# Running the short sample tile before the last prompt tile in a fused decoder-layer kernel

## The diff under test

The order of the tiles becomes 0, 1, 2, 4, 3. As the sample overwrites `aext`, the last 30 rows of tile 2 are kept in a new tile `atail` until tile 3 takes them. The sample's rows of the gates overwrite half of `gbc`, so two copies restore it from the other half. The sample's eight state outputs move from the end of its F to the start of its B. The norm of tile 2's MLP input no longer starts ahead of the sample's A1. `T_PE` goes from 22 to 20, so that 11 taps of tiles 1 to 3 are on VectorE instead of 9.

```diff
-T_PE = 22
+T_PE = 20
...
+        atail = sb("atail", [128, NCH, HC], BF16); atB = [Buf(f"at{c}") for c in range(NCH)]
...
-        for ti_ in range(1, NTILES):
+        ORDER = [0, 1, 2, 4, 3]
+        for ti_ in ORDER[1:]:
             plan += plan_A(ti_ == 4) + plan_F() + plan_B(ti_ == 4)
...
             def phase_A2():
+                if last_prompt:
+                    for j in range(NCH):
+                        S.op("pool", lambda e, j=j: e.tensor_copy(out=aext[:, j, 0:HC], in_=atail[:, j, :]),
+                             reads=[atB[j]], writes=[aB[j]])
...
                 if not sample and not last_prompt:
                     for j in range(NCH):
...
+                        if ti == 2:
+                            S.op("pool", lambda e, j=j: e.tensor_copy(out=atail[:, j, :], in_=aext[:, j, L:L + HC]),
+                                 reads=[aB[j]], writes=[atB[j]])
+                        else:
...
             def phase_B():
...
+                if sample:
+                    for t in range(LS):
+                        fm_rows_out(a32, a32B, NS, ncs.rearrange("(n j) d -> n j d", j=HC)[:, HC - LS + t, :],
+                                    ("o", "ncs1", t), col0=t * NS)
+                        fm_rows_out(u32, u32B, NS, nps.rearrange("(n j) d -> n j d", j=HP)[:, HP - LS + t, :],
+                                    ("o", "nps1", t), col0=t * NS)
...
+                if sample:
+                    S.op("sp", lambda e: e.dma_start(out=gbc[0:64, 0, :], in_=gbc[64:128, 0, :]),
+                         reads=[gbcB[0]], writes=[gbcB[0]], dma_key=("grs", 0))
                 n2_ = norm2()
-                if not last_prompt:
+                if not no_early_norm2[0]:
                     next(n2_)
...
             def F_gen():
...
                 if sample:
-                    for t in range(LS):
-                        fm_rows_out(a32, ...)
-                        fm_rows_out(u32, ...)
+                    S.op("sp", lambda e: e.dma_start(out=gbc[0:64, 1, :], in_=gbc[64:128, 1, :]),
+                         reads=[gbcB[1]], writes=[gbcB[1]], dma_key=("grs", 1))
                 yield
...
-        for ti in range(NTILES - 2):
-            tiles[ti][5][0] = tiles[ti + 1][0]
-        for ti in range(NTILES - 1):
+        for i_, ti in enumerate(ORDER[:-1]):
+            nxt = ORDER[i_ + 1]
+            if nxt != 4:
+                tiles[ti][5][0] = tiles[nxt][0]
+            else:
+                tiles[ti][10][0] = True
             tiles[ti][7][0] = True
-            tiles[ti + 1][8][0] = (lambda ti=ti: tiles[ti][7][0])
+            tiles[nxt][8][0] = (lambda ti=ti: tiles[ti][7][0])
...
-        for ti in range(1, NTILES):
-            if ti == NTILES - 1:
+        for i_ in range(1, NTILES):
+            ti, prev = ORDER[i_], ORDER[i_ - 1]
+            if ti == 4:
                 drain(tiles[ti][0]())
             tiles[ti][1]()
             cg = tiles[ti][2]()
-            fg_ = tiles[ti - 1][4]()
+            fg_ = tiles[prev][4]()
...
-        drain(tiles[NTILES - 1][4]())
+        drain(tiles[ORDER[-1]][4]())
```

## The program it belongs to

```python
def _layer(x, c, conv_hist, pool_hist, ...):
    mod = (silu(c) @ w_ada + b_ada)              # sh1, sc1, g1, sh2, sc2, g2
    h = _rms(x) * (1.0 + sc1) + sh1
    a_val, a_gate, u, ga, gb = split(h @ w_in)
    a = a_val * sigmoid(a_gate)
    a_ext = concatenate([conv_hist, a])          # 30 rows of history
    conv = depthwise_conv(a_ext, conv_w) + conv_b    # 31 taps along the sequence
    o_a = silu(layer_norm(conv)) @ w_conv_out
    u_ext = concatenate([pool_hist, u])          # 15 rows of history
    pooled = [window means of 2, 4, 8, 16 rows of u_ext, less u, by channel group]
    o_b = ((pooled @ pool_mix) * pool_scale) @ w_pool_out
    m = sigmoid(ga) * o_a + sigmoid(gb) * o_b
    x = x + g1 * (m @ w_out)
    h2 = _rms(x) * (1.0 + sc2) + sh2
    x = x + g2 * (square(relu(h2 @ w_ff1)) @ w_ff2)
    return x, a_ext[-30:], u_ext[-15:]           # then y = _rms(x) * final_g
```

## The kernel as it stood

| what | us |
|---|---|
| time, median of 2 runs | 1751.89 (1750.49 to 1753.28) |
| profiled execution, its own time | 1765.65 |
| its span, slowest core (2) | 1764.0 |
| spans of the 8 cores | 1716.0 to 1764.0 |
| TensorE busy | 1317.9 (75%) |
| VectorE busy | 740.9 (42%) |
| ScalarE busy | 514.4 (29%) |
| GpSimd busy | 290.7 (16%) |

### One profiled run, no edit

One profiled execution on the slowest core, in us unless ns is written; L12 is line 12 of the kernel. 1 busy time (PEld: TensorE's weight loads), 2 busy tenths in 40 slices (PEclk: granted clock), 3 DMA queues, 4 the chain that ended last, 5 costly groups with the idle time before them and its releaser, 6 DMA issues.

```text
span 1764.0 us, 31791 instructions; the slowest of 8 cores (1716.0 to 1764.0 us)
## 1 busy us (share of the span) xinstructions
PE 1317.9 (75%) x7670; PEld 733.1 (42%) x7760; DVE 740.9 (42%) x1957; ACT 514.4 (29%) x922; POOL 290.7 (16%) x399
## 2 busy tenths in 40 slices
PE   1599575788998554968998545989996794799256
PEld 1344223334457222434476222444583333458244
DVE  1159413527921234518921415449426341283210
ACT  1300222223530225122520224233503313550322
POOL 1100410030012520210022500200026001302100
PEclk9988677798998787988998777989998886799668
DMA  9890599394599784382589470542764336543566
GB/s 160 136 175 9 120 164 171 67 178 84 85 156 151 208 150 113 96 165 52 90 163 196 174 215 1 167 120 37 215 181 150 142 110 162 192 159 129 210 241 208
DMA packets 122780, 251.39 MB, mean 143 GB/s; under 512 B 4841, under 2 KB 98153, under 8 KB 106039
## 3 DMA queue, kind: packets, MB, share of 16 engines
q0 software_dynamic: 94448, 79.17, 33.9%
q1 hardware_dynamic: 23383, 152.87, 24.5%
q10 hardware_dynamic: 4768, 17.30, 3.0%
HBM read 285.06 MB, written 45.86 MB: 188 GB/s over the span
## 4 chain that ended last, share of the span: by engine, by line
PE 61%; DMA 19%; ACT 6%; DVE 6%; issue 4%; POOL 2%; ACTq 0%; SPq 0%; POOLq 0%; DVEq 0%
PE ps L986 12%; PE ps L1004 12%; PE ps L773 10%; PE ps L843 7%; DMA ring<-w_in 4%; DMA stg<-xp 4%; PE ps L874 4%; DMA ring<-wscr 4%; PE ps L931 3%; DMA ring<-w_f 3%; PE ps L741 3%; PE ps L947 3%; PE ps L737 3%; DMA ring<-w_ada 3%; ACT stg L511 1%
## 5 line engine op out<-in xcount | busy, mean ns | idle before, releaser
L1004 PE MATMUL ps<-ring,r2f 128*128 128x256 bf16 (+1 forms) x2176 | 249.0, 279 | 21.4 <-DMA ring<-w_f 16.7
L986 PE MATMUL ps<-s_t,ring 128*128 128x512 bf16 (+1 forms) x1259 | 235.3, 349 | 11.5 <-DMA ring<-wscr 7.8
L1004 PEld LDWEIGHTS ps<-ring,r2f 128*128 128x128 bf16 (+1 forms) x2176 | 218.3, 101 | 52.4 <-issue 24.4
L843 PE MATMUL ps<-h,ring 128*128 128x512 bf16 (+1 forms) x631 | 133.7, 378 | 112.5 <-DMA ring<-w_in 45.3
L795 DVE SCALAR_TENSOR_TENSOR cf<-aext,cw,cf 128x64 f32<-128x64 bf16 (+1 forms) x456 | 193.2, 498 | 0.0
L773 PE MATMUL ps<-aext,dgp 128*128 128x512 bf16 x759 | 184.7, 406 | 9.6 <-DVE dgp L770 8.5
L770 DVE TENSOR_SCALAR dgp<-identb,cw 128x128 bf16<-128x128 bf16 x776 | 171.6, 254 | 10.8 <-PE ps L773 8.5
L986 PEld LDWEIGHTS ps<-s_t,ring 128*128 128x128 bf16 x1280 | 113.3, 103 | 132.7 <-issue 12.6
L494 ACT ACTIVATE stg<-xres 128x1024 f32<-128x1024 f32 (+1 forms) x34 | 35.9, 1056 | 429.9 <-POOL xres L1014 252.6
L1011 DVE TENSOR_TENSOR tmp<-ps,gbc 128x256 f32<-128x256 f32 (+1 forms) x68 | 28.8, 424 | 278.6 <-PE ps L1004 274.9
L843 PEld LDWEIGHTS ps<-h,ring 128*128 128x128 bf16 x640 | 59.1, 107 | 186.3 <-issue 144.6
(11 more groups left out here) (117 smaller groups left out, 1427.7 us busy)
## 6 DMA issues: line engine op xcount, KB each, us to landing
ring<-wscr SPq DMA_DIRECT2D x97, 1024.0 KB, 6.5
wscr<-ring SPq DMA_DIRECT2D x32, 1024.0 KB, 8.1
ring<-w_f POOLq DMA_DIRECT2D x32, 1024.0 KB, 15.0
ring<-w_in POOLq DMA_DIRECT2D x19, 1024.0 KB, 15.3
ring<-w_ada POOLq DMA_DIRECT2D x12, 1024.0 KB, 22.4
stg<-xp ACTq DMA_DIRECT2D x16, 512.0 KB, 9.7
xres<-xp ACTq DMA_DIRECT2D x16, 512.0 KB, 6.7
yp<-stg SPq DMA_DIRECT2D x16, 512.0 KB, 4.3
```

Of the source, the lines that this page charges most:

```text
L843: S.op("pe", lambda e, jj=jj, k=k, pq=pq, slotX=slotX: e.matmul(pq[:, 0:NT], lhsT=slotX[:, k * 512 + jj * 128:k * 512 + (jj + 1) * 128], r ...
L986: S.op("pe", lambda e, jj=jj, k=k, pf=pf, slotF=slotF: e.matmul(pf[:, 0:NT], lhsT=slotF[:, k * 512 + jj * 128:k * 512 + (jj + 1) * 128], r ...
L1004: S.op("pe", lambda e, q=q, k=k, kk=kk, pw=pw, slotW=slotW: e.matmul(pw[0:R, 0:256], lhsT=r2f[:, k * 512 + q * 128:k * 512 + q * 128 + R], ...
```

## Expected

Prompt tiles were taken as bound by TensorE in F and by TensorE, VectorE and weights in turn in B, the sample by weights. Terms summed to +12 us, about +3 with smaller costs; forecast 1755 us, range 1728 to 1785.

## Timing with the edit

The edit cost 0.77% of the run time.

The changed kernel took 1762.63 us (median of 39 runs) where the kernel before took 1750.15 us beside it: the ratio is 1.0077, with a 95% interval of 1.0060 to 1.0094. It is slower by about 13 us, within the 2% that was called no change, and inside the forecast range. In some executions of either kernel four cores or all eight run at a lower clock and take longer; the ratio leaves these out, the medians don't.

What follows compares the result with a forecast made beforehand.

Steps and rivals of the forecast that it cites:

- forecast of no change: Whole kernel: a time within 2% of the kernel before, 1755 us; chance 0.81, against faster 0.09 and slower 0.10.
- Tile 3's VectorE taps lose their cover: B of tile 3 needs 66 us of VectorE taps, now hidden only by the sample's F (44 us): about +20 us.
- State rows ahead of the sample's weight loads: Sample's B: eight state-row outputs stand ahead of it on the queue of its weight loads, +12 us there.
- Two taps fewer on TensorE: Tiles 1 to 3: 16 matmuls fewer a tile, 3.5 us in each, about 10 us less.
- Tile 3's input norm moves into the sample's B: From B of tile 2 into the sample's B, where part may hide behind weight waits: say 6 us less.
- The deferred norm in tile 3's A2: Tile 3's A2: one row block in this norm instead of four, some 9 us less.
- the forecast's way to 1790 us: Sample's B, stalled by state rows and tile 3's norm, grows 35 us; loose taps add 20; end near 1790 us.
- The end: Tail of the kernel: −8 us as state-row outputs leave it, +13 us as tile 3 ends with four row blocks.
- smaller ends of the costs: Whole sum: with lower values of the costs it comes to about +3 us instead of +12.

## Looking back

### Why the forecast of no change was right, and where its sum was not

The main cause: moving the sample tile between tiles 2 and 3 took away hardly any wait of TensorE, it moved the waits, and added some. With the new order alone B of tile 2 fell by 31 us, the sample's MLP by 13 and A2 of tile 3 by 7, but the sample's B rose by 30, F of tile 3 by 14, F of tile 2 by 13 and B of tile 3 by 5. The gain of the change, two convolution taps fewer on TensorE in three tiles, was real (A2 is the stage with the convolution input and TensorE's taps, B the branches up to the output projection, F the MLP): with the old order and these taps alone the kernel took 0.988 of the time before (0.980 to 0.996), the three stages with the taps falling by 10.6 us together. The new order spent it. With the new order and the old taps the kernel took 1.0072, as slow as with both (1.0077), since in the new order the taps that left TensorE are no longer hidden on VectorE in tile 3: its B took 140 us with the old taps and 151 with the new.

- **Tile 3's VectorE taps lose their cover: +20 us forecast, +17 measured.** They run beside the sample's MLP, 40 us, instead of the 111 us of tile 2's. They ended 17 us after it, and B of tile 3 rose from 134 to 151 us. With 48 of the 88 tap instructions left out it took 132 us, and the whole fell from 1.0077 to 0.9970 of the time before. This term and its mechanism were right, and it is the largest single price.
- **State rows ahead of the sample's weight loads: +12 us forecast, +13 measured, by another path than forecast.** The sample's B fell from 86 to 73 us when its eight stores of state rows were left out with their transposes and evictions, and the whole by 11 us. The forecast had them hold up the weight loads on SyncE's queue, and these did begin 31 us instead of 18 us after the stage before. But TensorE's wait there (10.49 us) ended with ScalarE, 1.25 us after the weights had landed: the stores also kept ScalarE and the staging buffers, so the first loads of tile 3's rows for its norm were issued 27 us after F of tile 2, against 11 us without the stores. The two paths end nearly together; that the forecast, which saw one, had the right size is partly luck.
- **Two taps fewer on TensorE: −10 us forecast, −10.6 measured** by the stages of the old order with 20 taps.
- **Tile 3's input norm moves into the sample's B: −6 us forecast, −15 measured.** B of tile 2 gave up 32 us (168 to 136), and the sample's B, run without its state rows, was only 17 longer than before (56 to 73 us). If all of the 17 us are the norm's, nearly half of its time does not come back there; the norm was not timed alone. The 32 us could be forecast, from B of tile 2 at 168 us and B of tile 3, which has no such norm, at 134; the share that hides in the other place was a guess, and too small. It is also why the forecast's way to 1790 us did not come: the sample's B grew by 30 us and the loose taps cost 17, close to the 35 and 20 named for it, but B of tile 2 gave back 32.
- **The deferred norm in tile 3's A2** (that of the MLP input of the tile before, which is now the sample with one row block instead of four)**: −9 us forecast, −6.5 measured**, 81.2 to 74.7 us in the run with the new order and the old taps.
- **The end: +5 us forecast (−8 for the state rows that leave it, +13 for four row blocks instead of one), −2 measured.** The forecast did not count where each tile's MLP norm stands. The last tile has no A2 behind which its norm can run: before, the sample's stood open (its F falls by 13.6 us), now tile 3's does (F of tile 3 rises by 14.2). Together with an end that is shorter by 2.6 us this comes to −2; it is read from the traces, and no run changed it alone.
- **Missing from the forecast: F of tile 2, +13 us.** Its f32 weight blocks used to be issued during the long taps of tile 3; now they come right after the sample, whose A2 is too short to cover them and whose pooling sums stand ahead of them on GpSimd. TensorE waited 9.65 us for one of them. With all blocks read from bf16 copies F of tile 2 took 111 us again; F of tile 1, where the copies' stores then stood, took 6 us more, so the whole gained too little to be established.

The measured terms come to −10.6 −6.5 −15.1 +16.7 +13.3 −2.0 +13.3 −0.9 = +8 us, the last being the sample's A1 and A2; the timed difference is +13 us (10 to 16). The remaining 5 us (11 with the −6 of the first stages) stay open: the stages were read from one execution of each kernel, and its first tiles differ by more than that from core to core. The forecast sum of +12 us was close to the outcome because a missing +13 and two terms that were too high by 7 and 9 us nearly cancelled, which is luck. The stated 1755 us took smaller ends of the costs, which the forecast does not list; the sum as it stood, 1764, was nearer to the 1763 us measured.

### What to carry to other kernels

Here a short stage that waits for its weights, put in the middle of a pipeline, did not use the idle time of its neighbours; it took away the long stage that had covered their slow suppliers. Before such a swap, list for each stage what runs in its shadow (the other engine's share of the work, weight loads issued ahead, the next norm, small stores that share a queue, an engine or staging buffers with loads) and check that the new shadow is as long: here 66 us of VectorE work were set beside 40 us. And time the parts of a bundled change alone: two taps fewer on TensorE gave 0.4% to 2.0% in the old order and nothing in the new.

### What the runs showed of the hardware beyond that

In the thin stage TensorE's clock changed its level several times. Over the sample's B the mean granted clock was 0.61, between the two levels (1.2 and 2.4 GHz), with TensorE busy 37.44 of 84.00 us; it was 0.50 from 1290 to 1306, where TensorE was busy 4.22 of 16 us, and 1.00 from 1345 to 1352. Tile 3's A2 began at the full level, but after a wait of 2.97 us for weights the mean granted clock was 0.79 from 1357.6 to 1360 and 0.60 in the 3 us behind that. Two groups of eight matmuls there took 2.31 and 2.98 us, the later ones, at 1.00, 1.73:

```profile
1357.68 2.31 PE ps L747 x8
1360.00 2.98 PE ps L743 x8
1362.98 1.73 PE ps L747 x8
```

The two slow groups cost 1.8 us, a small price beside the others.
